# Key projections over two blocks of frames at once, with sums of squares, gates and first maxima at new places

**Profiler page.** The page is one execution under the profiler, slowest core; times in us unless marked ns, Lnnn a source line. Parts: engine busy times, 40 slices in busy tenths (PEclk is TensorE's granted clock), DMA queues, the critical chain, the costliest instruction groups (busy, mean ns, idle before and its releaser), DMA issues.

```text
span 571.8 us, 10543 instructions; the slowest of 8 cores (569.1 to 571.8 us)
## 1 busy us (share of the span) xinstructions
PE 545.1 (95%) x4120; PEld 516.7 (90%) x4120; DVE 374.2 (65%) x700; ACT 283.7 (50%) x544; POOL 109.5 (19%) x84
## 2 busy tenths in 40 slices
PE   1989999999999999999999999998999999999995
PEld 1979999999999999988888888998999999999994
DVE  3888734324323634766666765679999988988973
ACT  6644543251341656167777668465455344344313
POOL 1030753330302312336454330000000000000000
PEclk9989999999999999999999999999999999999998
DMA  8945112102022001111221151656556665565501
GB/s 226 313 131 164 35 43 75 56 20 75 1 75 76 19 1 37 38 38 39 75 75 39 38 172 45 192 185 190 194 182 214 191 194 175 186 187 178 175 1 73
DMA packets 24016, 63.22 MB, mean 111 GB/s; under 512 B 1824, under 2 KB 11168, under 8 KB 23328
## 3 DMA queue, kind: packets, MB, share of 16 engines
q1 hardware_dynamic: 23968, 62.55, 35.9%
HBM read 57.27 MB, written 1.05 MB: 102 GB/s over the span
## 4 chain that ended last, share of the span: by engine, by line
PE 81%; DVE 8%; ACT 4%; DMA 4%; issue 2%; SPq 0%; DVEq 0%; ACTq 0%
PE bank L1247 35%; PE bank L1319 17%; PE bank L1531 10%; PE bank L1405 8%; PE bank L1347 3%; PE bank L1395 3%; PE bank L1396 2%; DMA x_raw<-in_x 2%; DMA own_raw<-in_x_own 2%; DVE slot_k_lo L876 1%; DVE xT_lo L890 1%; PE bank L1366 1%; DVE slot_v_lo L876 1%; ACT xg_hi L823 1%; DVE slot_own_lo L876 1%
## 5 line engine op out<-in xcount | busy, mean ns | idle before, releaser
L1319 PE MATMUL bank<-WV_hi,xT_hi 128*128 128x260 f32 x272 | 78.2, 288 | 0.0
L1319 PE MATMUL bank<-WV_hi,xT_lo 128*128 128x260 f32 x272 | 77.0, 283 | 0.0
L1319 PE MATMUL bank<-WV_lo,xT_hi 128*128 128x260 f32 x272 | 76.8, 282 | 0.0
L718 ACT ACTIVATE prob<-bank,gate 128x260 f32<-128x260 f32 (+3 forms) x136 | 55.3, 425 | 39.0 <-PE bank L1396 33.2
L1247 PE MATMUL bank<-xT_hi,WK_hi 128*128 128x256 f32 (+1 forms) x256 | 73.1, 286 | 0.1
L1247 PE MATMUL bank<-xT_lo,WK_hi 128*128 128x256 f32 (+1 forms) x256 | 72.3, 282 | 0.0
L1247 PE MATMUL bank<-xT_hi,WK_lo 128*128 128x256 f32 (+1 forms) x256 | 72.0, 281 | 0.0
L1405 PE MATMUL bank<-prob,V 128*65 128x260 f32 (+3 forms) x272 | 68.0, 333 | 0.0
L519 POOL TENSOR_TENSOR x_sq<-x_sq 128x1024 f32<-128x1024 f32 (+5 forms) x24 | 36.4, 1517 | 122.2 <-ACT x_sq L649 121.0
L1319 PEld LDWEIGHTS bank<-WV_hi,xT_hi 128*128 128x128 f32 x272 | 51.2, 188 | 0.2
L1319 PEld LDWEIGHTS bank<-WV_lo,xT_hi 128*128 128x128 f32 x272 | 51.2, 188 | 0.2
(11 more groups left out here) (206 smaller groups left out, 1536.3 us busy)
## 6 DMA issues: line engine op xcount, KB each, us to landing
raw_late<-in_w_gate SPq DMA_DIRECT2D x21, 512.0 KB, 3.4
raw_late<-in_w_value SPq DMA_DIRECT2D x21, 512.0 KB, 3.7
raw_late<-in_w_down SPq DMA_DIRECT2D x21, 512.0 KB, 3.5
x_raw<-in_xb SPq DMA_DIRECT2D x7, 1024.0 KB, 6.0
K<-K SPq DMA_DIRECT2D x8, 516.0 KB, 4.2
raw_late<-in_w_out SPq DMA_DIRECT2D x5, 512.0 KB, 6.6
raw_first<-in_w_v SPq DMA_DIRECT2D x3, 520.0 KB, 4.2
raw_first<-in_w_q SPq DMA_DIRECT2D x3, 512.0 KB, 11.0
```

Of the source, the lines that this page charges most:

```text
L718: nc.scalar.activation(prob[s % PROBS][:, c0:QN], score_ps[s % 3][:, c0:QN], ACT.Exp, scale=SCALE, bias=gate[:, n, h:h + 1]).then_inc(exp_ ...
L1319: mm = nc.tensor.matmul(v_ps[v % 4][:, 0:VH], xT.part(a)[:, k, f0:f0 + P], WV.part(c)[:, w0:w0 + VH], start=k == 0 and y == 0, stop=k == K ...
```

**Timings so far.**

| | us |
|---|---|
| median of 3 runs | 574.22 (573.51 to 575.61) |
| the profiled execution: its own time | 573.65 |
| its span on the slowest core | 571.8 |
| spans of the 8 cores | 569.1 to 571.8 |
| PE busy / DVE busy / ACT busy / POOL busy | 545.1 / 374.2 / 283.7 / 109.5 |
| PE busy in 60 to 215 us (blocks) | 155.0 of 155 |
| PE busy in 215 to 250 us (last keys, first maxima, start of attention) | 34.38 of 35 |

**Computes.**

```python
def rmsnorm(x, g):
    xf = x.astype(jnp.float32)
    y = xf * lax.rsqrt(jnp.mean(xf * xf, axis=-1, keepdims=True) + EPS)
    return (y * g.astype(jnp.float32)).astype(x.dtype)

def forgetting_attention(q, k, v, f_logit):
    F = jnp.cumsum(jax.nn.log_sigmoid(f_logit.astype(jnp.float32)), axis=1)
    ...
        s = jnp.einsum('bqhd,bkhd->bhqk', qf[:, q0:q1], kf[:, :q1])
        decay = Fh[:, :, q0:q1, None] - Fh[:, :, None, :q1]
        p = jax.nn.softmax(jnp.where(causal, s + decay, NEG_BIG), axis=-1)
    ...

    for l in range(DEPTH):
        z = rmsnorm(h, norm1_g[l]) @ w_in[l]
        q, k, v, f_logit = ...
        a = forgetting_attention(q, k, v, f_logit).reshape(B, L, ATTN_WIDTH)
        p = multiscale_pool(u, w_pool[l], pool_scale[l])
        h = h + jnp.concatenate([a, p], axis=-1) @ w_out[l]
        ... # causal convolution over the up projection, silu, w_down, last rmsnorm
```

**Modification.** Keys are computed for groups of blocks: block 0, block 1, then blocks 2 and 3, 4 and 5, 6 and 7 together, with 512 columns in a matmul and one eviction of 512 columns for each unit. The values of both blocks of a group run before its keys. The rows of `xT` are rewritten channel tile by channel tile as the last key unit of a group has read them (`ring_read`), `x` is loaded in two halves, and the value units of a block wait for its `xT.lo` tile by tile. The sum of squares of an even block from 4 on is taken in the second key unit of the group before, that of blocks 3, 5 and 7 behind the second value unit of the block itself. The gate matmuls stand in the last group's second key unit (channel tile 5), the first maxima in its third and fourth unit. The diff, without renamed semaphores and counts:

```diff
 AT = {item: i for i, item in enumerate(STREAM)}
 OWN_UNITS = PAIRS + GROUPS
 FIRST = AT["pool", 0]
-STATS_AFTER = {0: 3, BLOCKS - 2: 2}
+KEY_GROUPS = [(0,), (1,)] + [(b, b + 1) for b in range(2, BLOCKS, 2)]
 STAGING = (0, 2, 3, 4, 5)
 EARLY_RAW, FIRST_RAW, LATE_RAW, LATE = 2, 4, 4, AT["out", 3]
 OWN_SLOTS, OWN_BANKS = 4, 6
...
-FIRST_MAX = {0: {2: [0], 3: [1], 4: [2], 5: [3], 6: [4], 7: [5]}, 1: {1: [6], 2: [7], 3: [8], 4: [9], 5: [10], 6: [11]},
-             2: {1: [12], 3: [13], 4: [14], 5: [15], 6: [16]}}
-FIRST_TURN, FIRST_SPREAD = (3, 2), (3, 5)
+FIRST_MAX = {2: {0: [0], 1: [1], 2: [2, 3], 3: [4], 4: [5], 5: [6, 7], 6: [8], 7: [9]},
+             3: {0: [10, 11], 1: [12, 13], 2: [14, 15], 3: [16]}}
+FIRST_TURN, FIRST_SPREAD, GATES_AT = (3, 4), (3, 6), (1, 5)
 OWN_PARTS = [(0, KT // 2), (KT // 2, KT)]
...
         def units_before(b):
             return sum(2 * len(block_tiles(x)) for x in range(b))
+        def group_cols(g):
+
+            first, last = xs(KEY_GROUPS[g][0]), xs(KEY_GROUPS[g][-1])
+            n = sum(xs(b)[1] for b in KEY_GROUPS[g])
+            return slice(first[0].start, last[0].stop), n, slice(first[2].start, last[2].stop)
+
         def xs(b):
             c0, n, p0 = block_cols(b)
...
             def load_x(b):
                 n = block_cols(b)[1]
-
-                if b:
-
-                    sp.wait_ge(xlo_done, KT * (b + 1))
-                    sp.wait_ge(sq_done, b + 1)
-                sp.dma_start(x_raw[:, :, 0:n], i_["x0"] if b == 0 else i_["xb"][b - 1]).then_inc(x_landed, 16)
+                for part, (k0, k1) in enumerate(OWN_PARTS):
+                    if b:
+
+                        sp.wait_ge(xlo_done, KT * b + k1)
+                        sp.wait_ge(sq_done, b + 1)
+                    sp.dma_start(x_raw[:, k0:k1, 0:n], i_["x0"][:, k0:k1, :] if b == 0 else i_["xb"][b - 1][:, k0:k1, :]) \
+                        .then_inc(x_landed[part], 16)
             def copy_keys(h):
...
                         .then_inc(xhi_done, 1)
             def block_squares(b):
-                act.wait_ge(x_landed, 16 * (b + 1))
+                for part in range(2):
+                    act.wait_ge(x_landed[part], 16 * (b + 1))
                 squares(x_sq, x_raw, block_cols(b)[1], b + 1)
             def x_hi(b):
                 ring, n, _ = xs(b)
-                act.wait_ge(x_landed, 16 * (b + 1))
                 if b == 0:
                     act.wait_ge(stats_done, 1)
                     act.wait_ge(xlo_done, KT)
-                if b > 1:
+                if b in (2, 3):
                     act.wait_ge(proj_done, K_UNIT + PAIRS * (b - 1))
                     act.wait_ge(v_done, units_before(b - 1))
                 for k in range(KT):
+                    if k in (0, KT // 2):
+                        act.wait_ge(x_landed[k // (KT // 2)], 16 * (b + 1))
+                    if b >= 4:
+
+                        g = b // 2
+                        if k < KT - 1:
+                            act.wait_ge(ring_read, (KT - 1) * (g - 2) + k + 1)
+                        else:
+                            act.wait_ge(proj_done, K_UNIT + PAIRS * (g + 1))
                     nc.scalar.activation(xT.hi[:, k, ring], x_raw[:, k, 0:n], ACT.Copy, scale=const("g1", k)) \
                         .then_inc(xhi_done, 1)
...
             for i in range(AT["k", 2], FIRST):
                 split_hi(i)
             for b in range(BLOCKS - 1):
-                block_squares(b + 1)
-                x_hi(b + 1)
-                early = 2 if b in STATS_AFTER else 0
-                values_out(b, part=range(early))
-                root(rstd[:, xs(b + 1)[0]], b + 2)
-                values_out(b, part=range(early, 6))
+                factor_of_next = rstd[:, xs(b + 1)[0]]
+                if b == 0:
+                    block_squares(b + 1)
+                    x_hi(b + 1)
+                    values_out(b, part=range(2))
+                    root(factor_of_next, b + 2)
+                    values_out(b, part=range(2, 6))
+                elif b % 2 == 0:
+                    x_hi(b + 1)
+                    block_squares(b + 1)
+                    values_out(b)
+                    root(factor_of_next, b + 2)
+                elif b == 1:
+                    block_squares(b + 1)
+                    x_hi(b + 1)
+                    root(factor_of_next, b + 2)
+                    values_out(b)
+                else:
+
+                    block_squares(b + 1)
+                    values_out(b)
+                    x_hi(b + 1)
+                    root(factor_of_next, b + 2)
             values_out(BLOCKS - 1, query_hi)
             for n, (src, function, scale, bias) in enumerate(((fz, ACT.Abs, 1.0, 0.0), (fe, ACT.Exp, -1.0, 0.0),
...
                 nc.vector.tensor_tensor(u32[:, g, :], own_ps[(U_UNIT + g) % OWN_BANKS][:, 0:UN], rstd_own[:, :],
                                         ALU.mult).then_inc(proj_out, 1)
-            def keys_out(b, m):
-                ring, n, pos = xs(b)
-                u = K_UNIT + PAIRS * b + m
-                dve.wait_ge(rstd_done, b + 2)
+            def keys_out(g, m):
+                ring, n, pos = group_cols(g)
+                u = K_UNIT + PAIRS * g + m
+                dve.wait_ge(rstd_done, KEY_GROUPS[g][-1] + 2)
                 dve.wait_ge(proj_done, u + 1)
                 nc.vector.tensor_tensor(K32[:, m, pos], proj_ps[u % 2][:, 0:n], rstd[:, ring], ALU.mult) \
                     .then_inc(proj_out, 1)
...
             factors(0)
             pool_out(3)
             split_lo(AT["k", 1])
-            for b in range(BLOCKS - 2):
+            for b in range(2):
                 keys_out(b, 0)
                 if b == 0:
                     split_lo(AT["k", 2])
...
                 keys_out(b, 3)
                 factors(b + 1)
                 token_factors(b + 1)
-            x_lo(BLOCKS - 1)
-            factors(BLOCKS - 1)
-            token_factors(BLOCKS - 1)
+            x_lo(3)
+            factors(3)
+            token_factors(3)
+            for g in range(2, len(KEY_GROUPS) - 1):
+                for m in range(PAIRS - 1):
+                    keys_out(g, m)
+                x_lo(2 * g)
+                keys_out(g, PAIRS - 1)
+
+                dve.wait_ge(proj_out, K_UNIT + PAIRS * (g + 1))
+                for b in (2 * g, 2 * g + 1):
+                    if b % 2:
+                        x_lo(b)
+                    factors(b)
+                    token_factors(b)
             def query_lo(m):
...
             dve.wait_ge(v_out, ALL_V)
             b_f = const("b_f").rearrange("p (t h) -> p t h", t=1).to_broadcast([P, TILES, HEADS])
             nc.vector.tensor_tensor(fz[:, :, :], fz[:, :, :], b_f, ALU.add).then_inc(f_step, 1)
-            keys_out(BLOCKS - 2, 0)
             def by_tile(name):
...
             nc.vector.tensor_tensor(fz[:, :, :], fe[:, :, :], fz[:, :, :], ALU.subtract).then_inc(f_step, 1)
             dve.wait_ge(f_step, 3)
             nc.vector.tensor_tensor(fz[:, :, :], fz[:, :, :], by_tile("valid"), ALU.mult).then_inc(f_step, 1)
-            keys_out(BLOCKS - 2, 1)
             for x, (src, dst) in enumerate(((fz, fe), (fe, ftot), (ftot, fe), (fe, ftot))):
...
                 nc.vector.tensor_copy(dst[:, 0:n, :], src[:, 0:n, :]).then_inc(f_step, 1)
                 nc.vector.tensor_tensor(dst[:, n:TILES, :], src[:, n:TILES, :], src[:, 0:TILES - n, :], ALU.add) \
                     .then_inc(f_step, 1)
-            keys_out(BLOCKS - 2, 2)
+            keys_out(len(KEY_GROUPS) - 1, 0)
             dve.wait_ge(f_summed, 1)
             f_sums = turn_ps[:, 0:TILES * HEADS].rearrange("p (t h) -> p t h", h=HEADS)
             nc.vector.tensor_tensor(gate[:, :, :], f_sums, by_tile("bias"), ALU.add).then_inc(gate_done, 3)
...
             dve.wait_ge(f_act, 4)
             nc.vector.tensor_scalar(gate8[:, :, :], gate[:, :, :], 1.0 / SCALE, None, ALU.mult).then_inc(gate_done, 3)
             dve.wait_ge(gate_done, 6)
-            keys_out(BLOCKS - 2, 3)
-
-            for m in range(PAIRS):
+
+            for m in range(1, PAIRS):
                 for x in [x for after_k in FIRST_MAX.get(m, {}).values() for x in after_k]:
                     maxima(0, x)
                 if m == FIRST_TURN[0]:
                     tops(0)
                 if m == FIRST_SPREAD[0]:
                     shifts(0)
-                keys_out(BLOCKS - 1, m)
+                keys_out(len(KEY_GROUPS) - 1, m)
             for h in range(HEADS):
                 for n in range(NS):
                     if h + 1 < HEADS:
...
                                               stop=last and x == len(ks) - 1 and y == 2)
                 return mm
-            def project(ps, w, w0, moving, between=None):
+            def project(ps, w, w0, moving, between=None, read=None):
                 for k in range(KT):
                     mm = split_products(ps, w, w0, moving, [k], k == 0, k == KT - 1)
                     if k == KT - 1:
```

(67 more changed lines are left out.)

**Forecast.** TensorE was taken to bound the stage: 574.2 - 0.5 (wide matmuls) + 4.0 (idle at the gates) + 0.3 (transposes) = 578.0, taken as 577.8 us, range 573.3 to 580.5 us.

**After the run.** New time over old: 1.017, so slower.

The changed kernel takes 584.21 us (median) against 574.22 us. The ratio is 1.017, with an interval of 1.0148 to 1.0192, or 9.8 us. One of the changed kernel's five runs was a slow one that the ratio leaves out, which is why the plain medians lie 10.0 us apart. The profiled execution has spans of 577.8 to 582.5 us over the cores, where they were 569.1 to 571.8 us.

What follows compares the result with a forecast made beforehand.

Steps and rivals of the forecast that it cites:

- The lateness of the gates: Block 7's last value eviction begins about 4.9 us behind the values; gates ready at about 14.3 us, TensorE idles about 4.5 us.
- The sum took the wait as the whole loss (+4.0 us): At the gate matmuls: TensorE idles about 4.5 us where 0.45 us was idle, counted as +4 us.
- The gain of wide matmuls: Key matmuls of six blocks: 288 wide ones replace 576 narrow ones, saving about 0.5 us, at most 1 us.
- The tighter turn: Behind the first maxima: the transposes of head 0 follow the last maximum more closely, costing +0.3 us.
- Loads, ring and evictions of the other blocks should stay hidden: In the blocks other than block 7: loads, ring and evictions add no time.

**Why the prediction was wrong.**

The prediction said slower, for the right first reason, and was 6.4 us too low: 577.8 us, at most 580.5 us, against 584.21 us.

The main cause of the 9.8 us is one wait: block 7's sum of squares stands behind the second value unit of block 7, so the gates are ready 14.7 us behind the values, where they were ready at 10.2, and TensorE idles 4.6 us ahead of them. Its clock then falls from 2.4 to 1.2 GHz: from 222 to 240 us the granted clock is 0.81 on six cores and 0.72 on the two others, which is 7 and 10 us at the low level. Most of the loss is that fall and what it sets off. With the sum taken early the ratio to the kernel before fell from 1.017 to 1.0053. With the wait kept as long as it was but filled with unused matmuls it fell to 1.0033. The late sum alone, put into the kernel before, made it 1.008, with a wait of 3.1 us, a shorter fall of the clock and no collision.

Step by step:

- **The lateness of the gates: right.** The prediction had the last value eviction begin 4.9 us behind the values and 4.5 us of idle at the gates; the trace has 4.9 and 4.64 us, where 0.45 us was idle before.
- **The sum took the wait as the whole loss (+4.0 us): this step failed.** A term was missing, TensorE's clock after the wait. The profile shows the fall: 0.50 of full speed granted from 226 to 234 us on the slowest core, and wide matmuls 0.43 us apart instead of 0.23. The Trainium skill ("TensorE: Matmul & The Clock Gate", section "What's actually happening") describes a clock that is halved after idling and restored by activity; the trace agrees in both levels, 0.50 and 1.00. With the gates left as late as in the changed kernel, filling the wait with unused matmuls took back 7.9 us, almost twice the wait.
- **A second missing term: VectorE held up by GpSimd.** The gates' last scaling took 4.28 us where it had taken 0.23 us, because GpSimd's 4.59 us subtraction had started 0.4 us ahead of it. It gave TensorE a second wait (1.2 to 1.9 us over the eight cores); on three cores the clock had come back by then and fell again behind it. With GpSimd made to wait for the gates the ratio was 1.0101 instead of 1.017. This term is not separate from the clock: with the wait filled, the gates' matmuls ran at full clock and VectorE came first by 0.14 us. The Trainium skill ("GPSIMD Engine Reference", section "Specifications") names contention on the memory interfaces that GpSimd shares with VectorE for instructions in a two-port mode; that this scaling ran in such a mode is not shown by the trace, only that it ended with GpSimd's instruction.
- **The gain of wide matmuls: right in sign, under-sized.** Predicted 0.5 us and at most 1; at 0.2323 us each instead of 0.2363 us for two narrow ones it is 288 x 0.0040 = 1.2 us, and the values stretch, which holds 192 of the 288, got 1.0 us shorter.
- **The tighter turn (the transposes of head 0 closer behind the last maximum): offset.** It was put at a loss of 0.3 us. With the clock undisturbed the stretch from first maximum to scores grew by 0.7 us, and the one from the gates to the first maximum shrank by 1.2 us.
- **"Loads, ring and evictions of the other blocks should stay hidden": right.** No wait of TensorE over 0.2 us stands in the blocks of the changed kernel.
- **What was taken as untouched: the MLP start.** From the scores to the first down matmul the kernel took 161.2 us instead of 159.3, and 163.8 on the slowest core. There TensorE waited 1.5 to 3.1 us instead of 1.2 to 1.6. The chain of waits shows the load behind it and the matmuls that follow, of the kernel before and then of the changed one (start us, us, what):

```profile
389.66 4.00 DMA raw_late<-in_w_value
...
398.56 3.13 PE bank L1247 x24
```

```profile
396.74 5.28 DMA raw_late<-in_w_value
...
406.91 5.11 PE bank L1290 x22
```

  The clock fell after that wait too, on six of the eight cores (0.86 from 396 to 420 us on the slowest), and 22 matmuls of the chain behind it took 5.11 us where 24 took 3.13. The loss was still there at 1.6 us with the sum early, and nearly gone (0.2 us) with the filled wait. Why the weights come later in some of these kernels was not settled; no run varied the loads themselves. In the two kernels with the sum at its early place it is 1.3 to 1.6 us in the profiled executions, while their medians are 2.5 to 3 us above the kernel before.

The account: filling the wait takes back 7.9 of the 9.8 us. In the profiled executions 5.2 us of it stand between the gates and the scores, which is the low clock with the collision that it sets off. Another 1.7 us stand at the MLP start, and there the tie to the low clock at the gates is not shown: with the sum early that clock stays full, and 1.6 us of the loss at the MLP start remain; with the late sum in the kernel before that clock falls on all cores, and the stretch keeps its 159.3 us. The other 1.9 us are what the later gates cost (4.5 us in the stretch to the gates) less what the rest gained: 1.0 us in the values and 0.4 us from the gates to the scores (17.4 against 17.8 us). That leaves 3.1 us where 1.9 was timed; the difference of 1.2 us is about the size by which the median of the kernel before itself moved between the measurements (574.2 to 575.3 us).

**What to carry to other kernels.**

When a change makes a busy TensorE wait for several microseconds in one piece, add to the wait the price of the lowered clock behind it, and look at what the slower matmuls in turn delay. A reduction that feeds a chain through three engines should be placed by when its result is needed, not by where TensorE has room: moving one 0.6 us sum back to its early place was worth 6.7 us. Where VectorE and GpSimd run close together, see which comes first: here an order that held by 0.14 us on every core at full clock was turned round when TensorE's clock fell.

**What the runs showed of the hardware.**

- One idle of 4.6 us brought the granted clock from 1.00 to 0.50 on all eight cores, and it was low for 7 to 10 us in all although matmuls ran again. In other runs the clock fell behind an idle of 3.1 us on all eight cores too (0.66 to 0.90 from 220 to 225 us), behind one of 1.7 us on one core of eight, and behind the 0.45 us of the kernel before on none.
- The length of the idle alone does not decide it. At the start of the MLP the clock fell behind waits of 1.8 to 3.1 us on six cores of the changed kernel, and not behind one of 1.9 us on a seventh. It stayed full behind one of 3.2 us on core 1 of the kernel whose GpSimd subtraction waits for the gates (the wait; then busy us, matmuls, granted clock, DMA share, GB/s):

```profile
PE bank L1291 <- DVE up L1215: 3.2, 1, 3.2
```

```profile
400.00:405.00 5.00, 1.80 (x15) 1.00 0.51 165
405.00:410.00 5.00, 4.94 (x30) 1.00 0.79 221
```

- An unused matmul can be cheaper than an idle: 19 of them, 4.6 us, made the changed kernel 7.9 us faster at unchanged data flow.
- A VectorE scaling of 128x136 float32 in SBUF took 0.23 us alone and 4.28 us beside a GpSimd subtraction of 64x2064, while in the kernel before maxima and a key eviction, which read PSUM, ran beside the same subtraction at 0.35 to 0.44 us each.
- The price of these float32r matmuls was nearly all columns: 0.118 us at 256, 0.2323 us at 512.
